# Value sums of the prompt's attention units as pairs of 64-column matmuls on the two halves of the array

## What was changed

For each tile of keys, the zero-padded 128-column stationary operand and the full 128 output rows give way to two matmuls, one for each head: a stationary operand of 64 columns (`V` from column 0 or 128, the heads' own values) and an output of 64 rows, on its own half. The moving operand, its 256 columns, the bank and the number of matmuls are the same. The order is now key tile first and head second: it was that before too. The zeros in `V` stay in place and are not read any more.

```diff
--- before.py
+++ after.py
@@ -664,12 +664,14 @@
                                        lhsT=vt[0:nk, 2 * j + h, :], rhs=PTs[0:nk, u % RT, 4 * h + half:4 * h + half + 3:2, :],
                                        start=(q == 0), stop=(q == len(parts) - 1))
             else:
-                parts = [(0, (i + 1) // 2 - i % 2, h) for h in range(2)] + [(1, i // 2 + 1, h) for h in range(2)]
-                parts = parts[2:] if p == 0 and i < 2 else parts
-                for q, (half, t, h) in enumerate(parts):
-                    ins = e.matmul(PS[:, b, 0:256].rearrange("p (a q) -> p a q", a=2),
-                                   lhsT=V[:, t, j, 64 * h:64 * h + 128], rhs=PTs[:, u % RT, 4 * h + half:4 * h + half + 3:2, :],
-                                   start=(q == 0), stop=(q == len(parts) - 1))
+                parts = [(0, (i + 1) // 2 - i % 2), (1, i // 2 + 1)]
+                parts = parts[1:] if p == 0 and i < 2 else parts
+                for q, (half, t) in enumerate(parts):
+                    for h in range(2):
+                        ins = e.matmul(PS[64 * h:64 * h + 64, b, 0:256].rearrange("p (a q) -> p a q", a=2),
+                                       lhsT=V[:, t, j, 128 * h:128 * h + 64],
+                                       rhs=PTs[:, u % RT, 4 * h + half:4 * h + half + 3:2, :],
+                                       start=(q == 0), stop=(q == len(parts) - 1))
             pv_mm.on(ins)
             free[b] = oev_sig(p, n)
 
```

## The computation

```python
z = jnp.einsum('btd,de->bte', x, w_in) + b_in
q, k, v, g_attn, x_lru, g_lru = jnp.split(z, SPLIT_POINTS, axis=-1)
# attention of one 64-frame chunk over its own and the two chunks before it (192 keys),
# 16 query heads of 64, 4 key/value heads
s = jnp.einsum('bnqhgd,bnkhd->bnhgqk', q, k) * (HEAD_DIM ** -0.5) - slopes * dist
s = jnp.where(valid, s, NEG_INF)
m = jnp.maximum(jnp.max(s, axis=-1, keepdims=True), sink)
e = jnp.exp(s - m)
p = e / (jnp.sum(e, axis=-1, keepdims=True) + jnp.exp(sink - m))
o = jnp.einsum('bnhgqk,bnkhd->bnqhgd', p, v)
...
u = jnp.concatenate([o * jax.nn.silu(g_attn), h * jax.nn.silu(g_lru)], axis=-1)
y = layer_norm(DEEPNORM_ALPHA * x + jnp.einsum('bte,ed->btd', u, w_out), ln_g, ln_b)
```

## Where the time went without the edit

| | us |
|---|---|
| time before, median of 3 runs | 874.03 |
| lowest and highest of the runs | 871.01, 874.98 |
| the profiled execution, its own time | 870.35 |
| its span on the slowest core | 869.3 |
| spans of the 8 cores | 861.9 to 869.3 |
| TensorE matmuls busy in the span | 826.1 (95%) |
| VectorE busy | 571.8 (66%) |
| ScalarE busy | 486.9 (56%) |

### Profiler output for the unedited kernel

The page is one execution under the profiler, slowest core; times in us unless marked ns, Lnnn a source line. Parts: engine busy times, 40 slices in busy tenths (PEclk is TensorE's granted clock), DMA queues, the critical chain, the costliest instruction groups (busy, mean ns, idle before and its releaser), DMA issues.

```text
span 869.3 us, 15093 instructions; the slowest of 8 cores (861.9 to 869.3 us)
## 1 busy us (share of the span) xinstructions
PE 826.1 (95%) x4732; PEld 433.2 (50%) x4732; DVE 571.8 (66%) x1280; ACT 486.9 (56%) x1100; POOL 73.3 (8%) x141
## 2 busy tenths in 40 slices
PE   5779999999999999899999999999999999999994
PEld 1235644444444444344566765656565665344442
DVE  2024598989889811665732559989899996048654
ACT  0055299997978801121246368989898985022211
POOL 9002000000000010300020000000000000000000
PEclk9999999999999999899999999999999999999997
DMA  9999799878678599998598327667767647896422
GB/s 125 158 194 169 124 115 135 130 108 104 104 111 111 96 164 233 240 215 215 194 180 141 50 48 119 108 99 113 109 108 98 106 82 125 161 333 236 178 97 73
DMA packets 99206, 121.93 MB, mean 140 GB/s; under 512 B 75116, under 2 KB 78700, under 8 KB 93240
## 3 DMA queue, kind: packets, MB, share of 16 engines
q0 software_dynamic: 19728, 60.33, 46.3%
q1 hardware_dynamic: 79400, 60.64, 29.0%
HBM read 145.71 MB, written 18.14 MB: 188 GB/s over the span
## 4 chain that ended last, share of the span: by engine, by line
PE 75%; DMA 12%; DVE 4%; issue 3%; ACT 3%; POOL 2%; SPq 0%; DVEq 0%; ACTq 0%; POOLq 0%
PE p_PS L548 51%; PE p_PS L680 13%; DMA s_woA<-wouta 5%; DMA s_lnb<-lnb 4%; DMA s_xT<-xt 3%; PE p_PS L561 3%; PE p_PS L670 3%; PE p_PS L636 2%; PE p_PS L603 2%; DVE s_yy L1170 1%; POOL s_w L1222 1%; POOL s_xT L1219 1%; DVE s_yy L1186 1%; ACT s_junk L905 1%; DVE s_xc L978 0%
## 5 line engine op out<-in xcount | busy, mean ns | idle before, releaser
L548 PE MATMUL p_PS<-s_xT,s_wb 128*128 128x512 bf16 (+2 forms) x2528 | 461.9, 339 | 1.0 <-DMA s_wb<-win 1.0
L548 PEld LDWEIGHTS p_PS<-s_xT,s_wb 128*128 128x128 bf16 x2528 | 242.8, 98 | 190.7 <-issue 8.7
L905 ACT ACTIVATE s_junk<-s_yy,s_lnst 128x2048 bf16<-128x2048 f32 (+1 forms) x17 | 33.2, 1952 | 206.6 <-DVE s_lnst L1201 206.6
L680 PE MATMUL p_PS<-s_woB,s_uT 128*128 128x512 bf16 x512 | 120.5, 383 | 5.7 <-DVE s_yy L1186 4.3
L680 PE MATMUL p_PS<-s_woA,s_uT 128*128 128x512 bf16 x512 | 121.9, 386 | 3.3 <-DMA s_woA<-wouta 3.3
L874 ACT ACTIVATE s_Pe<-s_ssc,s_negm 128x193 bf16<-128x193 f32 (+3 forms) x272 | 118.6, 447 | 3.1 <-DVE s_negm L1050 2.0
L1186 DVE SCALAR_TENSOR_TENSOR s_yy<-s_yy,p_PS 128x512 f32<-128x512 f32 x66 | 43.3, 683 | 91.1 <-DMA s_yy<-xp 68.9
L680 PEld LDWEIGHTS p_PS<-s_woA,s_uT 128*128 128x128 bf16 x512 | 50.8, 99 | 66.6 <-issue 8.7
L680 PEld LDWEIGHTS p_PS<-s_woB,s_uT 128*128 128x128 bf16 x512 | 50.1, 98 | 67.4 <-issue 8.8
L1046 DVE TENSOR_TENSOR s_ssc<-p_PS,s_bias 128x384 f32<-128x384 f32 (+3 forms) x136 | 66.8, 533 | 25.1 <-PE p_PS L636 22.0
L1215 POOL DMA_DIRECT2D s_wb<-win x62 | 33.4, 549 | 564.4 <-PE p_PS L548 556.8
(11 more groups left out here) (136 smaller groups left out, 779.7 us busy)
## 6 DMA issues: line engine op xcount, KB each, us to landing
s_wb<-win POOLq DMA_DIRECT2D x62, 512.0 KB, 6.3
s_yy<-xp SPq DMA_DIRECT2D x16, 1024.0 KB, 11.4
yp<-s_yy SPq DMA_DIRECT2D x15, 1024.0 KB, 5.9
s_woA<-wouta POOLq DMA_DIRECT2D x8, 1024.0 KB, 14.1
s_xT<-xt POOLq DMA_DIRECT2D x16, 272.0 KB, 28.4
s_xT<-xt POOLq DMA_DIRECT2D x16, 256.0 KB, 17.9
s_woB<-woutb POOLq DMA_DIRECT2D x8, 512.0 KB, 17.2
s_w<-w POOLq DMA_DIRECT2D x16, 128.0 KB, 16.3
```

The costliest lines, as they stand in the source:

```text
L548: ins = e.matmul(PS[:, b, 0:hi - lo], lhsT=wpart(p, i, k), rhs=xT[:, k, lo:hi], start=(k == 0), stop=(k == 15))
L680: ins = e.matmul(PS[:, b, :], lhsT=uT[:, k, t * 128:t * 128 + 128], rhs=rhs, start=(k == 8), stop=(k == 7))
L905: ysq_a.on(e.activation(out=junk[:, 0:w], in_=yy[:, yb, 0:w], func=AF.Square, bias=lnst[:, yb, 5:6], accum_out=lnst[:, yb, 6:7]))
```

## A guess before measuring

The prediction took TensorE to bound the kernel in the attention stretches; terms of 0.6 + 2.8 + 1.2, put at about 4.5 us, came off 874.0 us, giving 869.5 us, range 866.5 to 876.5.

## Measured

Change in run time: -0.37%.

The changed kernel took 870.46 us, median of 17 runs, beside 873.71 us for the kernel before in the same runs: ratio 0.9963, 95% interval 0.9954 to 0.9971. That is 3.2 us, or 0.37%, faster. One of the 17 runs of the changed kernel, at 967.3 us, had a lower granted clock on one die and is left out of the ratio. The profiled execution took 870.81 us, no less than the profiled one before (870.35); the spans of its eight cores lie between 859.7 and 869.8 us, 10 us apart. A single span therefore says little about 3 us, and what follows is read inside the two stretches with attention.

A forecast was written before the change was run, and what follows sets the result against it.

The forecast's parts named there:

- Step 1: In the attention stretches: TensorE is the bound, busy 229.80 of 230 us, so time saved on it is saved at the end.
- Step 2: Value sums of a prompt unit: two heads' halves stream side by side, 0.44 us becomes about 0.22, so 0.22 us removed.
- Step 3: At each end of a value-sum group on TensorE: a change of tiling costs about 0.10 us on entry, 0.11 on exit.
- Step 4: Value-sum groups by neighbour: alone between projections 0.01 us gained, beside scores 0.1 us each, two units sharing switches 0.2 us.
- an even spread of the gain: Follow-up runs' rival, attention stretches: every paired unit saves the same wherever it stands; 1.6 us for the units without tiled neighbours.
- The sum: Whole kernel: 0.6 + 2.8 + 1.2, put at about 4.5 us off 874.0, so 869.5 us.
- the 0.6 us of small gains: Value-sum groups in the attention stretches: 0.01 us left per unit after both switches, 0.6 us in the sum.
- 2.8 us for 28 groups beside scores: About 28 of some 58 value groups have scores as neighbour, their switch already paid: 0.1 us each, 2.8 us.
- 1.2 us for six groups of two units: About 6 value groups hold two units, which share both switches: 0.2 us each, 1.2 us.
- The strongest way to slower: Prompt value sums: 256-column pairs wait for halves' weight loads, 60 full units lose 0.12 us each, about 877 us; slower 0.19.

## Review

### Why the prediction was right, and where its sum was off

**The main cause.** The change made the kernel 3.2 us faster (870.46 beside 873.71 us, ratio 0.9963, interval 0.9954 to 0.9971). Two 64-column matmuls on different halves of the array stream at the same time, and by the starts of all matmuls in the two attention stretches this takes 12.2 us off the time from one value sum to the next. TensorE gives 8.2 us of it back, 4.0 in front of the groups of value sums and 4.2 behind them, and a further 0.6 between the full-array matmuls that follow: 3.4 us are left. The loss is the switch of the array between one full tile and two halves (its tiling), 0.09 to 0.10 us each way. It is a cost of each group and not of each matmul, and it is not seen in busy time, which fell by 12.1 us.

**Step 1, TensorE bounds the stretches, so what it saves is saved at the end: right but for one place.** It was busy for 229.80 of 230 us before and 229.68 after; the two stretches together became 3.37 us shorter and the kernel 3.25. The place is a wait for ScalarE that took back 0.2 us, told at the sum below.

**Step 2, halves overlap, and each unit of four saves 0.22 us of streaming: right in kind, a little large.** A unit is one chunk of 64 frames for one pair of key/value heads, four matmuls of value sums. The saving was read from the output projection's sample rows, 16 half-width matmuls in the 1.89 us of 8 full-width ones. With both heads sent to the same half, the unit held TensorE for 0.56 us in place of 0.34 and the kernel was 1.0% slower than before (interval 0.64 to 1.38%): the overlap makes the saving. But the first pair of a group takes 0.133 us to the next pair, not 0.11. So four matmuls went from 0.327 us between first and last start to 0.136, a saving of 0.19.

**Step 3, a switch of tiling costs about 0.10 us in front and 0.11 behind: right.** It was read from the gaps in front of and behind the scores, which work on row halves. In the change, where full-array matmuls stand in front of a group, the gap there grew by 0.093 us; behind a group it grew by 0.096, and by 0.010 at the matmul after that. Between value sums and scores, both of them tiled, no more was paid than between scores and full-array matmuls before. With the first key tile in the padded form and the second as a pair, a unit between full-array matmuls held TensorE for 0.54 us in place of 0.44 and the kernel was 0.65% slower than before (interval 0.51 to 0.78%): half of the streaming saving and both switches. The Trainium skill has this in the page TensorEngine Tiling, section Key Properties: "Mode switching requires drain". The trace agrees in that a pause shows at each such change, with 0.09 to 0.10 us at each side of a group.

**Step 4, a unit alone gains nothing, one beside scores gains 0.1 us, two in a group 0.2 more: right.** The net of a group of one unit between full-array matmuls was -0.002 us and 10 ns more on the second matmul behind it; beside scores it was -0.10 or -0.11; with two units, -0.22 alone and -0.32 or -0.33 beside scores. Pairs only in the 35 units that have a tiled neighbour gave ratio 0.9956 (0.9943 to 0.9970). Pairs only in the others gave 1.0004 (0.9984 to 1.0023), and in their trace the stretches were 0.46 us longer than before on seven of eight cores, where an even spread of the gain asks for 1.6 us less.

**The sum, 4.5 us (its terms add up to 4.6), came out at 3.4: the term that was mis-sized is the 0.6 us of small gains.** It counted 0.01 us for each of some 58 groups, and this was not there. The other two terms, 2.8 us for 28 groups beside scores and 1.2 us for six groups of two units, came out as they were put, and give 4.0. From that go 0.2 us for the 25 groups alone, which lost 8 ns each, as their first pair takes 0.02 us more than was reckoned. Some 0.25 us go for the four units with a single key tile, at the start of the prompt, which were not set apart: they save one stream of 0.11 us and pay the same switches, and the two of them without scores beside them lost 0.108 us each, and 10 ns more behind them. And 0.21 us go at one gap between gate matmuls, where TensorE waited for a read-out on ScalarE before and after, so that what was saved ahead of it was lost. The predicted 869.5 us is 1 us from the measured 870.5 and inside the range, but the range of 866.5 to 876.5 us also held no gain at all, so the time by itself bears out little of the working; the starts do. The highest chance, 0.43, was put on faster, beside 0.38 for the same: the sum stood at 0.5% and the gain was 0.37%.

**The strongest way to slower, that pairs of 256 columns wait for the halves' weight loads and the time is about 877 us: it did not happen.** It was drawn from the samples' value sums, whose second pair starts 0.23 us after the first. In the prompt's units the second pair starts 0.133 us after the first. The samples' second pair works on 32 rows and the first on 128, and it still starts 0.23 us after; the prompt's pairs keep 128 rows. That the change of row count is a switch of the same kind fits with both, and was not tried by itself.

### What to carry to other kernels

Before matmuls are packed on parts of the array, count the groups and their neighbours: in this kernel a group pays 0.09 to 0.10 us on each side where a full-array matmul is the neighbour and nothing new where a matmul in parts is, and 0.02 more because its first pair takes 0.133 us and not 0.109. It gets back 0.11 us for each pair of 256 columns that overlaps, so two pairs between full-array matmuls come out even. Pack where the switch is already paid or where more pairs follow each other (four in a row gained 0.22 us), pack the whole group or none of it, and leave the rest: that choice had a ratio of 0.9956, which its interval (0.9943 to 0.9970) does not part from the 0.9963 of packing all, and the attention stretches in its trace were 3.8 us shorter than before, beside 3.4. And judge such a change by starts from one group to the next; busy time fell by nearly four times what the kernel gained.

### What the runs showed of the hardware that was not expected

- The two halves do not seem to keep to one order between them. With the matmuls issued as head 0, head 0, head 1, head 1, the unit took 0.345 us, as with the heads alternating (0.342), and its four starts were 0, 7, 134 and 140 ns, though two matmuls on one half start 0.11 to 0.133 us apart. So the matmul that started at 7 ns was the third in the program. This is inferred, as the records do not name the head. The Trainium skill, in the page TensorE: Matmul & The Clock Gate, section Part 3: Packing small matmuls — row/col tiling, has matmuls start and end strictly in program order. For the starts the measurement differs, and the measurement decides. The record that carries the unit's semaphore increment was the last to start in both orders.
- Behind a switch, the first matmul on a half is 0.133 us ahead of the next one there, against 0.109 us for those that follow, with the same 256 columns.
- A switch from one tiling into another (scores on row halves to values on column halves) costs no more than one from or to the full array: the scores ahead of value sums held TensorE for 0.27 us before and after.
